# Reading a weight stream as 256 rows of 4 KB per slot instead of 128 rows of 8 KB

**Profile.** One profiled execution on the slowest core, in us unless ns is written; L12 is line 12 of the kernel. 1 busy time (PEld: TensorE's weight loads), 2 busy tenths in 40 slices (PEclk: granted clock), 3 DMA queues, 4 the chain that ended last, 5 costly groups with the idle time before them and its releaser, 6 DMA issues.

```text
span 631.6 us, 8766 instructions; the slowest of 8 cores (624.1 to 631.6 us)
## 1 busy us (share of the span) xinstructions
PE 450.7 (71%) x3824; PEld 233.7 (37%) x3824; DVE 165.3 (26%) x275; ACT 116.5 (18%) x205; POOL 112.3 (18%) x173
## 2 busy tenths in 40 slices
PE   2999989998796698656656655666656665566555
PEld 2999979797365353312211111222211100000000
DVE  3877759999471421000000000000000000000000
ACT  4836663353212332000000000000000100000000
POOL 4799986830011000000000000000000000000000
PEclk9999988899997798955575555555565655555566
DMA  8999939989999999999999999999999999999992
GB/s 226 348 328 328 331 129 290 340 298 316 321 298 350 346 345 342 338 326 348 343 348 341 341 327 332 345 347 341 330 342 341 342 344 344 336 335 343 340 341 106
DMA packets 31375, 203.04 MB, mean 321 GB/s; under 512 B 3665, under 2 KB 5649, under 8 KB 7912
## 3 DMA queue, kind: packets, MB, share of 16 engines
q1 hardware_dynamic: 30392, 201.29, 94.6%
q0 software_dynamic: 256, 0.56, 0.4%
q10 hardware_dynamic: 688, 0.62, 0.3%
HBM read 201.61 MB, written 0.85 MB: 321 GB/s over the span
## 4 chain that ended last, share of the span: by engine, by line
DMA 59%; PE 17%; POOL 8%; DVE 7%; issue 4%; ACT 3%; SPq 1%; DVEq 0%; POOLq 0%; ACTq 0%
DMA ring<-stream 59%; PE ps L1318 17%; POOL tmp L476 3%; POOL ang L476 2%; DVE low L966 2%; DVE part L966 1%; POOL w_t L476 1%; DVE bu L966 1%; ACT up L683 1%; PE ps L1321 1%; POOL rows_f L476 1%; POOL pow_in L476 1%; DVE bu L1250 1%; DVE agg L1092 1%; SPq L405 0%
## 5 line engine op out<-in xcount | busy, mean ns | idle before, releaser
L1318 PE MATMUL ps<-ring,h_t 128*32 128x256 f32 x1408 | 151.2, 580 | 90.1 <-DMA ring<-stream 88.7
L1318 PE MATMUL ps<-ring,ff_t 128*32 128x512 f32 (+1 forms) x360 | 82.1, 1005 | 52.0 <-DMA ring<-stream 52.0
L1318 PEld LDWEIGHTS ps<-ring,h_t 128*32 128x32 f32 x1408 | 51.0, 149 | 184.3 <-DMA ring<-stream 127.2
L1318 PE MATMUL ps<-h_parts,w_hi 128*128 128x256 f32 x512 | 71.6, 294 | 0.2 <-ACT w_hi L683 0.2
L1318 PEld LDWEIGHTS ps<-h_parts,w_hi 128*128 128x128 f32 x512 | 67.6, 201 | 3.8 <-ACT w_hi L683 1.6
L966 DVE TENSOR_TENSOR ff<-ps,sg 128x128 f32<-128x128 f32 x11 | 3.2, 292 | 242.5 <-ACT sg L954 242.5
L966 DVE TENSOR_TENSOR low<-ring,w_hi 128x1024 fp32r<-128x1024 f32 x39 | 54.3, 1397 | 8.6 <-ACT w_hi L683 7.9
L1318 PEld LDWEIGHTS ps<-ring,ff_t 128*32 128x32 f32 x360 | 9.3, 137 | 124.1 <-DMA ring<-stream 90.8
L683 ACT ACTIVATE w_hi<-ring 128x1024 fp32r<-128x1024 f32 x40 | 41.3, 1052 | 36.0 <-PE ps L1318 33.6
L954 ACT ACTIVATE sg<-ps 128x128 f32<-128x128 f32 x11 | 3.1, 278 | 238.8 <-PE ps L1318 238.8
L1318 PE MATMUL ps<-h_parts,low 128*128 128x256 f32 x256 | 37.1, 288 | 2.0 <-DVE low L966 2.0
(11 more groups left out here) (219 smaller groups left out, 384.1 us busy)
## 6 DMA issues: line engine op xcount, KB each, us to landing
ring<-stream SPq DMA_DIRECT2D x183, 1024.0 KB, 32.6
ring<-stream SPq DMA_DIRECT2D x6, 512.0 KB, 11.7
xt<-xt SPq DMA_DIRECT2D x4, 512.0 KB, 10.3
b_sb<-b SPq DMA_DIRECT2D x4, 512.0 KB, 8.8
bias_copies<-bias_sb ACTq DMA_DIRECT2D x1, 576.0 KB, 17.5
c_sb<-c SPq DMA_DIRECT2D x1, 512.0 KB, 14.2
bt<-bias_copies POOLq DMA_DIRECT2D x4, 128.0 KB, 9.4
gate_w<-gatew SPq DMA_DIRECT2D x1, 384.0 KB, 7.7
```

The source lines that it names most:

```text
L1318: return nc.tensor.matmul(o, a, b, start=start, stop=stop)
```

**Starting point.**

| what | value |
|---|---|
| time, median of 3 runs | 635.58 us (635.07 to 637.26) |
| span of the profiled execution, slowest core | 631.6 us |
| spans of the 8 cores | 624.1 to 631.6 us |
| moved by DMA | 203.04 MB, mean 321 GB/s |
| DMA packets | 31375, of them 7912 under 8 KB |
| PE busy | 450.7 us (71%) |
| DVE, ACT, POOL busy | 165.3, 116.5, 112.3 us |

**Reference program.**

```python
def reference(x, ...):
    for l in range(DEPTH):                      # DEPTH = 1
        h = rms_norm(x, attn_norm[l])
        proj = h @ w_in[l]
        u, q, kc, vc, ks_, vs_, kw, vw, gates = jnp.split(proj, IN_SPLITS, axis=-1)
        y_ssm = s5_glu(u, ...)
        y_nsa = nsa_mixer(q, kc, vc, ks_, vs_, kw, vw, gates, ...)
        x = x + jnp.concatenate([y_ssm, y_nsa], axis=-1) @ w_out[l]
        h = rms_norm(x, ffn_norm[l])
        x = x + swiglu(h, w_ffn_gate[l], w_ffn_up[l], w_ffn_down[l])
    return rms_norm(x, final_norm)
```

**Change tried.** In DRAM a slot is no longer 128 rows of 8 KB but two blocks, each of 128 rows of 4 KB: the first holds columns 0 to 1023 of all partitions, the second columns 1024 to 2047. One transfer reads both blocks. What lies in SBUF is the same for all slots but the last, in which the host now puts the columns of each half side by side, so that each half is one block; the matmuls on it take their columns from there.

```diff
-                sp.dma_start(ring[b][:], stream[i]).then_inc(slot_in[b], 16)
+                sp.dma_start(ring[b][:].rearrange("p (h c) -> p h c", h=2), stream[i].rearrange("h p c -> p h c")
+                             ).then_inc(slot_in[b], 16)
...
-            sp.dma_start(ring[0][:, 0:half_slot], stream[0, :, 0:half_slot]).then_inc(first_half_in[0], 16)
+            sp.dma_start(ring[0][:, 0:half_slot], stream[0, 0]).then_inc(first_half_in[0], 16)
             load_x(1)
-            sp.dma_start(ring[0][:, half_slot:], stream[0, :, half_slot:]).then_inc(slot_in[0], 16)
+            sp.dma_start(ring[0][:, half_slot:], stream[0, 1]).then_inc(slot_in[0], 16)
...
             for n in range(2):
-                to, of = (t.rearrange("p (j h c) -> p j h c", j=JT, h=2)[:, :, n]
-                          for t in (ring[last_b][:], stream[SLOTS - 1]))
-                sp.dma_start(to, of).then_inc(slot_in[last_b] if n else last_half_in, 16)
+                sp.dma_start(ring[last_b][:, half_slot * n:half_slot * (n + 1)], stream[SLOTS - 1, n]
+                             ).then_inc(slot_in[last_b] if n else last_half_in, 16)
...
                     last = mm(ps[OWN * j:OWN * (j + 1), 7, c], ff_t[:, ROUNDS - 1, P - OWN:],
-                              slot(SLOTS - 1)[:, COLS * j + c.start:COLS * j + c.stop], start=False, stop=(n == 1))
+                              slot(SLOTS - 1)[:, COLS // 2 * (JT * n + j):COLS // 2 * (JT * n + j + 1)], start=False, stop=(n == 1))
...
-    return slots
+    slots[-1] = slots[-1].reshape(P, JT, 2, COLS // 2).transpose(0, 2, 1, 3).reshape(P, SLOT)
+    return slots.reshape(SLOTS, P, 2, SLOT // 2).transpose(0, 2, 1, 3)
```

More of the change, by code:

```diff
@@ L409, in _ @@
             load_x(0)
-            sp.dma_start(ring[0][:, 0:half_slot], stream[0, :, 0:half_slot]).then_inc(first_half_in[0], 16)
+            sp.dma_start(ring[0][:, 0:half_slot], stream[0, 0]).then_inc(first_half_in[0], 16)
             load_x(1)
-            sp.dma_start(ring[0][:, half_slot:], stream[0, :, half_slot:]).then_inc(slot_in[0], 16)
+            sp.dma_start(ring[0][:, half_slot:], stream[0, 1]).then_inc(slot_in[0], 16)
             load_x(2)
             load_x(3)
-            sp.dma_start(ring[1][:, 0:half_slot], stream[1, :, 0:half_slot]).then_inc(first_half_in[1], 16)
-            sp.dma_start(ring[1][:, half_slot:], stream[1, :, half_slot:]).then_inc(slot_in[1], 16)
+            sp.dma_start(ring[1][:, 0:half_slot], stream[1, 0]).then_inc(first_half_in[1], 16)
+            sp.dma_start(ring[1][:, half_slot:], stream[1, 1]).then_inc(slot_in[1], 16)
             sp.dma_start(cst[:], consts[:, :]).then_inc(cst_in, 16)
```

**Outcome.** The edit cost 1.2% of the run time.

| | before | after |
|---|---|---|
| time, median of 4 runs each | 635.33 us | 643.53 us (642.85 to 643.84) |
| ratio of after to before | | 1.0124, 95% interval 1.0104 to 1.0144 |
| span of the profiled execution, slowest core | 631.6 us | 641.8 us |
| DMA packets | 31375 | 54031 |
| first matmul on a feed-forward slot, mean of the 8 cores | 244.3 us | 244.3 us |

The account below looks back on a forecast made before the run. The prediction took the DMA stream to bound the long stage. Finer rows were priced at 0 us and the last slot at 1.5 us gained: 635.6 - 1.5 = 634.1 us, range 626 to 643.

Parts of the forecast that it names:

- The stream sets the pace in the long stage: From 300 to 600 us: DMA share 1.00 at 340 GB/s, PE busy 184.5 of 300 us.
- Rows of 4 KB cost nothing over the stream: Steady stream: finer rows priced at 0 us, several us either way, from 344 GB/s between 8 and 32 us.
- The strongest way to slower: All stream rows: 10 ns unhidden per extra row, 14.6 us, about 650 us in all; slower had chance 0.26.
- Issuing twice the rows stays below a slot's time: Queue issue: twice the rows need about 0.7 to 1.3 us, below the 3.1 us in which a slot arrives.
- A shallower queue is deep enough: DMA queues: less data may stand in them; at 32.6 us from issue to landing even half suffices.
- Most of the lost time at the end: Tail, 614 to 626 us: of 6.1 us lost, most is engines ending unequally, which stays.
- The 1.5 us: Tail: gain given to replacing the last slot's 1 KB rows, whose second issue lasts 11 us.

**Why the prediction was wrong.**

**The main cause.** The kernel took 643.5 us instead of 635.3. The change doubled the rows from 8 to 16 per DMA engine and slot, and every row takes its DMA engine about 9 ns that don't depend on its size. An undisturbed row of 8 KB takes 309 ns, one of 4 KB 159 ns, one of 2 KB 84 ns: 75 ns for each 2 KB and 9 ns besides. Where the stream is the limit the engines are busy all the time (DMA share 1.00), and the lengths of their packets add up to the time of a slot, so nothing hides this. The 72 ns for 8 rows, and a little more held-up time, make the 83 ns by which a slot takes longer: 3.163 us instead of 3.080, 331 or 332 GB/s instead of 340 or 341 on all eight cores. With the same count of 4 KB rows but the old order in DRAM the kernel took 643.7 us at 333 GB/s, as the changed one took 643.5; with 2 KB rows it took 661 us at 319 to 321 GB/s; with 8 KB rows and gaps between them 632 us at 340. The kernel before took 633.5 us beside these runs. Whether the 9 ns arise in reading, in writing or in between, no run shows.

The Trainium skill, "DMA: Bandwidth & Descriptors", names under "Why small descriptors are slow (HBM only)" a fixed overhead of about 3 cycles for each packet on an engine's internal bus, and calls joining packets worth it only at 256 B or less. A fixed cost per packet is seen here, 9 ns of it. Rows were lengthened and shortened here, and no short packets joined; but the 1.2% that the fixed cost took with rows of 4 KB, on a stream that bounds the kernel, speak against reading 256 B as the size above which it no longer counts.

**Point by point.**

- *The stream sets the pace in the long stage, and TensorE waits for it.* This held: the DMA share is 1.00 in the changed kernel too, and TensorE is busy 181 of 300 us.
- *Rows of 4 KB cost nothing over the stream, as the stretch from 8 to 32 us, where they are mixed with 8 KB rows, moved 344 GB/s.* This is the step that failed: the term was put at 0 us, and it measured 83 ns a slot, 11 us over the stretch in which the stream is the limit. I read one core, and it was the best of eight: in the kernel before the cores show 308 to 344 GB/s in that stretch, 326 in the mean. An effect of 2.7%, diluted by 8 KB rows, can't be seen in one core's rate over so short a stretch with so wide a spread. In the changed kernel, where all stream rows have 4 KB, the cores show 313 to 324 there, 318 in the mean, so what evidence there was pointed the other way. The steady stretch of 300 us, in which the eight cores agree within 1 GB/s, has the precision but had no 4 KB rows. The lengths of single packets, 309 ns for 8 KB and 159 ns for 4 KB, both stood in the trace of the kernel before, and they give the answer at once: 1464 more rows per engine x 9 ns = 13 us of DMA time. This is core 5 of the kernel before, the one with the lowest rate (the last three figures are PEclk, DMA share and GB/s):

```profile
8.00:32.00 24.00, 22.81 (x150) 20.31 (x151) 17.95 (x30) 18.83 (x29) 17.52 (x32) 1.00 0.98 308
```

- *The strongest way to slower: 10 ns for each extra row, 14.6 us, about 650 us.* This was the true mechanism, with nearly the true price (9 ns), though the 10 ns stood there without a row that gave them. Its total was too high because I charged it over the whole kernel. Up to 245 us the stream isn't the limit for good: the engines catch up while SyncE waits for buffers to come free, the mean rate to 200 us is 302.4 GB/s before and 301.5 after, and the first feed-forward matmul starts at 244.3 us in the mean of the cores in both kernels. From there to the last matmul on the stream the changed kernel needs 11.1 us more (634.8 against 623.7 us in the mean of the cores). That is what the rate tells: about 142 MB behind 200 us, 418 us at 340.5 GB/s and 429 at 331.5. The timed medians differ by less, 8.2 us (6.6 to 9.1 by the interval), for two reasons that the runs show. The four runs of the kernel before that stand beside the result are high: 635.33 us, where 7 and 16 later runs of it have medians of 633.54 and 632.83. And the time is that of the slowest core, which lies 3.2 us above the mean of the eight in the 7 runs, but only 1.7 us in the four of the changed kernel. The mean span of the eight cores is 628.9 and 628.6 us in the later runs of the kernel before, and 639.9 in the changed one: 11.0 to 11.3 us more, as the rate tells. With the same count of rows in the old order it is 640.0. Why the cores end closer together after the change is open.
- *Issuing twice the rows stays below a slot's time, as most of the 2.3 us of an issue is waiting for room.* Right. The shortest issue went from 327 to 367 ns; and with 8 KB rows and, from the first feed-forward slot on, at most seven slots unused or under way, so that there was nearly always room, the median issue took 328 ns in place of 2308:

```profile
L398 SPq DMA_DIRECT2D ring<-stream x183: 327/328/2077, 9.4 to 628.3; - x183
```

- *A shallower queue is deep enough.* Right: with 8 KB rows and 19.5 us from issue to landing the cores still moved 338 to 341 GB/s, where the changed kernel with 23.1 us moved 331 or 332.
- *Most of the lost time at the end is engines that finish unequally, and the 1 KB rows of the last slot cost 1.5 us of it.* The first half held. In the mean of the cores 9.2, 6.0, 4.4, 2.8, 1.7 and 1.3 of the 16 engines are busy in the last six microseconds of the stream before the change, and 13.2, 9.4, 6.7, 4.3, 2.5 and 1.4 after it; what is missing to 16 adds up to 4.4 and 3.7 us of the stream's time. The 1.5 us are not borne out. With the last slot alone changed the engines end more evenly still (15.3, 13.9, 11.5, 7.8, 4.3 and 1.9 in one execution), but the ratio of the times was 0.9989 (0.997 to 1.0008), and the mean of the eight cores only 0.6 us less, give or take as much. The 11 us for which the issue of the last half slot lasted before were for the most part a wait for room in the queue, as 512 rows of 2 KB were issued in as little as 367 ns; shortening them to 2.9 us brought no more than that.

**What to carry to other kernels.**

Where transfers from DRAM are the limit, make rows as long as the layout allows, also above 4 KB, as 8 KB rows beat 4 KB rows by 1.2% of the whole kernel here, and price a change of their size by rows per engine times the fixed time of a row, taken from the lengths of undisturbed packets of two sizes in the trace. Charge it only from the point on at which the stream is the limit for good. Before a rate is taken as evidence for an effect of 2 or 3%, look at the same stretch on all cores: if they differ by 10%, one core's rate tells nothing of such an effect.

**What was not expected of the hardware.**

- The length of an undisturbed packet is a straight line from 8 KB down to 512 bytes, and most packets are undisturbed: 63% of the 8 KB packets took at most 312 ns, 80% of the 4 KB ones at most 162, 91% of the 2 KB ones at most 87. So the engines lose time in the minority of packets that are held up, and the fixed 9 ns come on top of that. Without them an undisturbed packet moves 27.3 bytes per ns (4096 / 150); sixteen times that is 437 GB/s, where 340 were had. The Trainium skill, "DMA: Bandwidth & Descriptors", "Where 436 GB/s comes from", derives 435.2 GB/s from the 16 ports, and the undisturbed packets agree (437). It also says that for reads from HBM the memory side binds, at about 358 GB/s; but a fixed rate of the memory alone should not change with the size of the rows, and here the rate was below that bound and fell with it from 340 to 332 and 319.5.
- The held-up time per 8 KB changes little with the count of rows: 76, 79 and 73 ns for rows of 8, 4 and 2 KB.
- Gaps of 512 bytes between rows of 8 KB cost nothing (340 GB/s on all cores), and two blocks 512 KB apart at most 1 to 1.5 GB/s.
